# A mixture-of-experts stage: slot table by one-hot products on TensorE, and one expert fixed and dense

### What does this kernel compute?

```python
def hierarchical_moe(h, w_grp, b_grp, w_exp, b_exp, w_gate, w_up, w_down):
    ...
    grp_logits = (t @ w_grp + b_grp).astype(jnp.float32)
    grp_prob = jax.nn.softmax(grp_logits, axis=-1)
    g_idx = jnp.argmax(grp_logits, axis=-1)
    p_grp = jnp.max(grp_prob, axis=-1, keepdims=True)
    exp_logits = (t @ w_exp + b_exp).astype(jnp.float32).reshape(-1, N_GROUPS, EXPERTS_PER_GROUP)
    in_grp = jnp.einsum('tg,tge->te', jax.nn.one_hot(g_idx, N_GROUPS, dtype=jnp.float32), exp_logits)
    top_logit, top_idx = lax.top_k(in_grp, TOP_K)
    weights = jax.nn.softmax(top_logit, axis=-1) * p_grp
    expert_id = g_idx[:, None] * EXPERTS_PER_GROUP + top_idx
    combine = ...   # T x 32: the two weights at the token's experts, else 0
    y = sum over experts e of  ((silu(t @ w_gate[e]) * (t @ w_up[e])) * combine[:, e]) @ w_down[e]
```

### What does the change do?

The slot table never goes to DRAM. DVE makes, for each of the four (token half, choice) groups, a one-hot of the slot in its block (128 wide) and a one-hot of the block times three values (output row, token, weight); four accumulating products on TensorE give the table in PSUM, and DVE copies it out. Expert 0 is taken out of the ranking and computed for all 256 tokens from hT, with weight zero where a token does not use it; its three chunks are loaded during the output stage, once the mixers' buffers are free, and its products are put among the router's steps. 31 experts are left in 18 blocks, in another order: two-block, pair, quad, single; the last item is a quad. The fill of the gather buffers moves from GpSimd to ScalarE.

```diff
...
-            large = [(n,) for n in range(8)]
-            medium = [(8 + 2 * n, 9 + 2 * n) for n in range(4)]
-            small = [tuple(range(16 + 4 * n, 20 + 4 * n)) for n in range(4)]
-            items = [x for n in range(4) for x in (large[2 * n], small[n], large[2 * n + 1], medium[n])]
-            items = [x for n in range(4) for x in (large[2 * n], small[n], large[2 * n + 1], medium[n])]
+            NOWHERE = 65536.0
+            STAT = 0
+            NTWO, NONE, NPAIR = 3, 7, 15
+            NRANK = NEXP - 1
+            big = [(n,) for n in range(NTWO)]
+            one = [(n,) for n in range(NTWO, NONE)]
+            pair = [(NONE + 2 * n, NONE + 2 * n + 1) for n in range(4)]
+            quad = [tuple(range(NPAIR + 4 * n, NPAIR + 4 * n + 4)) for n in range(4)]
+            items = [x for n in range(3) for x in (big[n], pair[n], quad[n], one[n])] + [one[3], pair[3], quad[3]]
+            chunks = [("st", kind, None) for kind in "ABD"] + [(r, kind, ranks) for ranks in items for kind in "ABD" for r in ranks]
...
-            mo_pe = Steps(sem(L + "moe_pe"), ["lg", "rank", ("X", 0)] +
+
+            mo_pe = Steps(sem(L + "moe_pe"), ["lg", ("sA", 0), "rank", ("sB", 0), ("sA", 1), ("sB", 1), "table", ("sH", 0), ("sD", 0),
+                                              ("sH", 1), ("X", 0), ("sD", 1)] +
-            mo_ac = Steps(sem(L + "moe_act"), ["e0", "e1", ("xa", 0)] +
+            mo_ac = Steps(sem(L + "moe_act"), ["e0", "e1", "fill", ("ssilu", 0), ("ssilu", 1), ("shh", 0), ("shh", 1), ("xa", 0)] +
-            mo_dv = Steps(sem(L + "moe_dve"), ["blank", "x0", "x1", "M", ("ord", 0), "slot", ("ord", 1), ("ord", 2), ("ord", 3), "ent",
-                                               ("xd", 0)] +
+            mo_dv = Steps(sem(L + "moe_dve"), ["x0", "x1", "M", ("ord", 0), ("ord", 1), "hot", ("ord", 2), ("ord", 3), "slot",
+                                               ("sh", 0), ("sh", 1), ("sy", 0), ("xd", 0), ("sy", 1)] +
-            stream.append(lambda sp, out_pe=out_pe: out_pe.wait(sp, ("mm", 1, 1)))
...
+            def load_static(sp, layer=layer, load_chunk=load_chunk, STAT=STAT):
+                for n in range(3):
+                    load_chunk(sp, n, *(io[f"w_{what}{layer}"][STAT] for what in ("gate", "up", "down")))
+
+            def load_experts(sp, layer=layer, mo_pe=mo_pe, mo_dv=mo_dv, order=order, chunks=chunks, NRAW=NRAW, load_chunk=load_chunk,
...
                 for n, (r, kind, ranks) in enumerate(chunks):
+                    if r == "st":
+                        continue
                     if n >= NRAW:
                         was, what, of = chunks[n - NRAW]
-                        mo_pe.wait(sp, ({"A": "GA", "B": "G", "D": "D"}[what], final_block[of]))
+                        if was == "st":
+                            mo_pe.wait(sp, ("s" + what, 1))
+                        else:
+                            mo_pe.wait(sp, ({"A": "GA", "B": "G", "D": "D"}[what], final_block[of]))
...
+            release_ring(L + "mixers")
+            stream.append(load_static)
+            stream.append(lambda sp, out_pe=out_pe: out_pe.wait(sp, ("mm", 1, 1)))
...
                     mo_ac.mark(A.activation(rr[:, 66:68], rr[:, 66:68], ACT.Exp), "e1")
+                    for q in range(NXR):
+                        ins = A.copy(xr[q], HN[:, 0, :])
+                    mo_ac.mark(ins, "fill")
+                    for t in range(NT):
+                        mo_pe.wait(e, ("sB", t))
+                        mo_ac.mark(A.activation(sg[t], PS[:, 4 + t, 0:FE], ACT.Silu), ("ssilu", t))
+                    for t in range(NT):
+                        mo_pe.wait(e, ("sH", t))
+                        mo_ac.mark(A.copy(hTs[t], PS[:, 6, t * FE:t * FE + FE].rearrange("p (f s) -> p f s", f=2)), ("shh", t))
                     x_half(0)
...
+                    mo_ac.wait(e, "e0")
+                    c(V.tensor_reduce(rr[:, 4:6], v(8, 8), AX, ALU.add))
+                    mo_ac.wait(e, "e1")
+                    c(V.tensor_copy(odds, rr[:, 66:68]))
+                    V.reciprocal(gate2, rr[:, 4:6])
+                    c(V.tensor_scalar_add(least, odds, 1.0))
+                    c(V.reciprocal(least, least))
+                    c(V.tensor_tensor(weight[:, :, 0], least, gate2, ALU.mult))
+                    c(V.tensor_tensor(weight[:, :, 1], weight[:, :, 0], odds, ALU.mult))
...
                     ranked(0)
+                    ranked(1)
...
-                    mo_dv.mark(V.scalar_tensor_tensor(at, sa, float(NBLK), sb_, ALU.mult, ALU.add), "slot")
-                    for n in (1, 2, 3):
-                        ranked(n)
...
-                    e.wait_ge(s_tab, 16 * 6)
+                    c(V.tensor_scalar(sb_u, su, 7, None, ALU.logical_shift_right))
+                    c(V.tensor_copy(sb_f, sb_u))
+                    mo_ac.wait(e, "fill")
+                    e.wait_ge(s_xrow, 16)
+                    V.tensor_tensor(hot_block, bc(iota[:, 0:NBLK], 1, NA), bc(sb_f, 2, NBLK), ALU.is_equal)
+                    c(V.scalar_tensor_tensor(sa_f, sb_f, -float(P), low, ALU.mult, ALU.add))
+                    V.tensor_tensor(hot_slot, bc(iota, 1, NA), bc(sa_f, 2, P), ALU.is_equal)
+                    mo_dv.mark(V.tensor_tensor(hot_values, bc(hot_block, 2, 3), bc(values, 3, NBLK), ALU.mult), "hot")
+                    ranked(2)
+                    ranked(3)
+                    for f, total_of in ((2, ws), (0, srow)):
+                        c(V.tensor_tensor(product2, own[:, :, :, STAT].rearrange("p t j -> p (t j)"), values[:, :, f], ALU.mult))
+                        c(V.tensor_reduce(total_of, product2.rearrange("p (t j) -> p t j", t=NT), AX, ALU.add))
+                    c(V.tensor_scalar(slost, srow, 0.0, NOWHERE, ALU.is_equal, ALU.mult))
+                    c(V.scalar_tensor_tensor(swhere, srow, -1.0, slost, ALU.add, ALU.add))
+                    mo_pe.wait(e, "table")
+                    V.tensor_copy(weight_of, PS[:, 7, 2 * NBLK:3 * NBLK])
+                    c(V.tensor_scalar(lost, PS[:, 7, 0:2 * NBLK], 0.0, NOWHERE, ALU.is_equal, ALU.mult))
+                    mo_dv.mark(V.scalar_tensor_tensor(where, PS[:, 7, 0:2 * NBLK], -1.0, lost, ALU.add, ALU.add), "slot")
+                    for t in range(NT):
+                        mo_ac.wait(e, ("ssilu", t))
+                        mo_dv.mark(V.scalar_tensor_tensor(hmid[t], PS[:, 4 + t, FE:2 * FE], ws[:, t:t + 1], sg[t], ALU.mult, ALU.mult),
+                                   ("sh", t))
+                    for t in range(NT):
+                        if t:
+                            x_half(0)
+                        mo_pe.wait(e, ("sD", t))
+                        mo_dv.mark(V.tensor_tensor(yb[t], PS[:, 2 * t:2 * t + 2, :].rearrange("p n d -> p (n d)"), MOD[:, 5, :], ALU.mult),
+                                   ("sy", t))
...
                     def gate_up(i):
                         b, ranks, first = blocks[i]
                         mo_ac.wait(e, ("xa", i))
                         mo_dv.wait(e, ("xd", i))
+                        if i == 0:
+                            mo_dv.wait(e, ("sy", 0))
...
+                    def static_part(kind, t):
+                        mo_pe.mark(gate_up_part(kind, ("st",), 4 + t, hT[:, :, t * P:(t + 1) * P]), ("s" + kind, t))
                     mo_pe.mark(router_logits(e, 1), "lg")
+                    static_part("A", 0)
                     mo_dv.wait(e, "M")
                     T_.matmul(PS[:, 1, 0:2 * NEXP], before, mine.rearrange("p t x -> p (t x)"), start=True, stop=True)
                     mo_pe.mark(T_.matmul(PS[:, 1, 2 * NEXP:4 * NEXP], ones, mine.rearrange("p t x -> p (t x)"), start=True, stop=True),
                                "rank")
+                    static_part("B", 0)
+                    static_part("A", 1)
+                    static_part("B", 1)
+                    mo_dv.wait(e, "hot")
+                    for a in range(NA):
+                        ins = T_.matmul(PS[:, 7, 0:3 * NBLK], hot_slot[:, a, :], hot_values[:, a].rearrange("p f b -> p (f b)"),
+                                        start=a == 0, stop=a == NA - 1)
+                    mo_pe.mark(ins, "table")
+                    mo_dv.wait(e, ("sh", 0))
+                    mo_pe.mark(flip_hidden(0), ("sH", 0))
+                    mo_ac.wait(e, ("shh", 0))
+                    mo_pe.mark(down_part(("st",), 0, hTs[0]), ("sD", 0))
+                    mo_dv.wait(e, ("sh", 1))
+                    mo_pe.mark(flip_hidden(1), ("sH", 1))
                     turn(0)
+                    mo_ac.wait(e, ("shh", 1))
+                    mo_pe.mark(down_part(("st",), 2, hTs[1]), ("sD", 1))
                     for i in range(NBLK):
...
                     e.dma_start(x_rows.rearrange("(t p) d -> p t d", p=P), HN).then_inc(s_xrow, 16)
-                    c(nc.gpsimd.memset(xr_all, 0.0))
-                    mo_dv.wait(e, "blank")
-                    whole = table.rearrange("(p n) w -> p (n w)", p=P)
```

(125 more changed lines are left out.)

43 lines of the change are left out of this document (8 added, 35 removed).

### What does the profiler show before the change?

The page is one execution under the profiler, slowest core; times in us unless marked ns, Lnnn a source line. Parts: engine busy times, 40 slices in busy tenths (PEclk is TensorE's granted clock), DMA queues, the critical chain, the costliest instruction groups (busy, mean ns, idle before and its releaser), DMA issues. The chain is left out here.

```text
span 2536.0 us, 44419 instructions
## 1 busy us (share of the span) xinstructions
PE 2250.5 (89%) x17488; PEld 1685.1 (66%) x17488; DVE 1335.7 (53%) x2499; ACT 861.5 (34%) x1576; POOL 128.4 (5%) x159
## 2 busy tenths in 40 slices
PE   6998999999799999999999989967977699669775
PEld 3884999967368999999999969733433297334322
DVE  3675667546996666666666666641211376412112
ACT  3453444321395444444444445511100155101001
POOL 1000000000000000000000000011110010111110
PEclk9998999999799999999999989988998899879998
DMA  8236000056796555655555565037999750279995
GB/s 309 100 109 225 3 3 3 3 215 225 267 294 216 188 188 184 189 185 188 185 188 189 182 259 194 31 104 272 395 398 400 280 221 35 99 268 396 392 389 202
DMA packets 154701, 518.16 MB, mean 204 GB/s; under 512 B 21943, under 2 KB 24167, under 8 KB 149687
## 3 DMA queue, kind: packets, MB, share of 16 engines
q1 hardware_dynamic: 138526, 489.87, 53.9%
q0 software_dynamic: 16032, 26.25, 3.1%
HBM read 523.22 MB, written 24.28 MB: 216 GB/s over the span
## 5 line engine op out<-in xcount | busy, mean ns | idle before, releaser
L254 PE MATMUL PS<-over,over 128*128 128x256 f32 (+1 forms) x2080 | 675.4, 325 | 9.6 <-ACT ring L717 3.0
L255 PE MATMUL PS<-over,over 128*128 128x256 f32 (+1 forms) x2080 | 674.7, 324 | 0.0
L256 PE MATMUL PS<-over,over 128*128 128x256 f32 (+1 forms) x2080 | 673.2, 324 | 0.0
L254 PEld LDWEIGHTS PS<-over,over 128*128 128x128 f32 x2080 | 398.3, 192 | 44.4 <-issue 5.9
L255 PEld LDWEIGHTS PS<-over,over 128*128 128x128 f32 x2080 | 398.2, 191 | 31.1 <-issue 0.5
L256 PEld LDWEIGHTS PS<-over,over 128*128 128x128 f32 x2080 | 397.5, 191 | 31.2
L2039 DVE TENSOR_TENSOR over<-ring,over 128x1024 fp32r<-128x1024 f32 x256 | 312.9, 1223 | 110.0 <-ACT over L2035 110.0
L3230 PE MATMUL PS<-ring 128*32 128x512 f32 (+2 forms) x1120 | 293.8, 660 | 65.8 <-DMA ring<-in_w_up 61.4
L2035 ACT CAST over<-ring 128x1024 fp32r<-128x1024 f32 x256 | 267.6, 1046 | 179.7 <-PE PS L256 176.8
L3230 PEld LDWEIGHTS PS<-ring 128*32 128x32 f32 (+2 forms) x1120 | 106.1, 153 | 228.2 <-issue 219.5
L3200 DVE SCALAR_TENSOR_TENSOR ring<-PS,ring 128x256 f32<-128x256 f32 x38 | 18.4, 484 | 339.7 <-ACT ring L3076 339.7
(11 more groups left out here) (500 smaller groups left out, 2697.3 us busy)
## 6 DMA issues: line engine op xcount, KB each, us to landing
ring<-in_mod_w SPq DMA_DIRECT2D x64, 1024.0 KB, 5.7
ring<-in_peer_u SPq DMA_DIRECT2D x128, 512.0 KB, 3.4
ring<-in_peer_v SPq DMA_DIRECT2D x128, 512.0 KB, 4.1
ring<-in_w_gate SPq DMA_DIRECT2D x128, 512.0 KB, 12.5
ring<-in_w_up SPq DMA_DIRECT2D x128, 512.0 KB, 16.9
ring<-in_w_down SPq DMA_DIRECT2D x64, 1024.0 KB, 18.6
ring<-in_w_in SPq DMA_DIRECT2D x12, 2048.0 KB, 11.1
ring<-in_dn_w SPq DMA_DIRECT2D x8, 2048.0 KB, 8.6
```

Of the source, the lines that this page charges most:

```text
L254: nc.tensor.matmul(out, lhs[0], rhs[0], start=start, stop=False)
L255: nc.tensor.matmul(out, lhs[0], rhs[1], start=False, stop=False)
L256: return nc.tensor.matmul(out, lhs[1], rhs[0], start=False, stop=stop)
```

### What were the times without the change?

| what | value |
|---|---|
| median of 3 runs | 2537.97 us (2537.52 to 2547.31) |
| profiled execution: time, span | 2538.2 us, 2536.0 us |
| busy share of the span: PE, DVE, ACT, POOL | 89%, 53%, 34%, 5% |
| gate and up products (L3230): busy, idle before | 293.8 us, 65.8 us (61.4 of it for in_w_up) |
| transposes of gathered rows (L3238): busy, idle before | 43.1 us, 69.2 us for the gathered rows |
| DMA queue of the weights, whole program | 489.87 MB, 53.9% of 16 engines |

### Faster or slower?

Change in run time: -2.5%.

The kernel after takes 2476.53 us (median of 4 runs, 2471.2 to 2481.84), the kernel before beside it 2538.14 us: 0.9751 of it, 95% interval 0.9725 to 0.9778, or 61.6 us less. The forecast was 2494 us, 44 us less.

The account below looks back on a forecast made before the run. The weight queue was taken to set the expert stage's end. Per layer, 10 us of stall, 7.7 us for 3 MB and 3 us of table traffic made 21 us, twice 42; forecast 2494 us, range 2466 to 2524.

Parts of the forecast that it names:

- the queue sets the end: Expert stage from 1780 us on: the weight queue sets the end, with a DMA share of 1.03 at 411 GB/s.
- the 3 MB are worth 7.7 us a layer: Fixed expert's weights, moved to where the queue is nearly idle (47 GB/s, 1650 to 1700): 7.7 us saved a layer.
- the stall comes from buffers that a late PE holds: Weight queue, 1740 to 1780: 16 full buffers of 1 MB, used by a late PE; stall about 8 instead of 18.5 us.
- how far the first block moves: Start of routed work: first gather at about 1711 instead of 1721.34, first routed block at 1724 instead of 1731.
- Stall and table traffic: Weight queue, each layer: 10 us from less stall, and 3 us from competing table traffic between 1700 and 1720.
- the first weights of the stage come 1 us later: Start of the expert stage: the first order group comes about 1 us later.
- the way to slower: Fixed products at granted 0.50 take 40 us, first routed block past 1735, each layer loses 8 us: 2554 us; slower 0.05.
- the path through DRAM: Slot table before the first gather: products and some ten small DVE operations replace 17 us of scatters and read-back wait.

### Why the prediction had the direction and fell 18 us short of the size

**The main cause.** The kernel became 61.6 us faster (2538.14 to 2476.53 us), and the largest part of it, 28 us, is that the first rows are gathered earlier: the slot table no longer goes through DRAM, so that the first routed block starts 12.5 us earlier in layer 0 (33.5 instead of 46.0 us after the stage's start, which is the store of the normalised rows) and 13.6 us earlier in layer 1. The weight queue, which sets the end, had stood with its 16 buffers full until that block and half of the next had run (SP's wait of 14.4 us); from 1740 to 1780 it moved 222 and 207 GB/s in layer 0, and moves 331 and 402 now. With nothing but a DRAM round trip of 9 KB put back before the first gather the kernel took 2500.82 us, where it would take 2473 on that chip: 28 us of the gain, a stall of 17.2 us in layer 0 where 4.0 were left, and the first block again at 45.3 us. The second part is the fixed expert's weights, loaded in the stage before: with 3 MB a layer put back on the queue it took 2488.32 us, 15 us more. The new order of the items counts for little: putting the four-expert item back to second place gave 2480.89 us, and the new order alone in the old kernel 2533.41 against 2536.0 us, both within or near the measurement's uncertainty. With the round trip, the 3 MB and the old order all back it took 2526.38 us against 2477.88 for the kernel after and 2539.0 for the kernel before; the last 12.6 us are not separated by a run, and their cause stays open.

**Right: the queue sets the end, and the 3 MB are worth 7.7 us a layer.** The prediction priced the fixed expert's 3 MB at 7.7 us, 15.4 us in two layers; putting 3 MB a layer back on the queue cost 15 us.

**Right: the stall comes from buffers that a late PE holds.** The one-for-one price shows it. The kernel after was profiled twice. Against the second profile, the round trip of 9 KB moved the first block from 32.8 to 45.3 us after the stage's start in layer 0 and from 31.1 to 45.4 in layer 1, by 12.5 and 14.3 us, and the two stages became 12.6 and 14.0 us longer. Against the first profile the block moved by 11.8 and 11.9 us, and the stages became 12.2 and 9.9 us longer.

**Mis-sized: how far the first block moves.** The prediction put the first gather at about 1711 and the first routed block at 1724 instead of 1731, 7 us earlier, and so 10 us less stall in a layer. The gather came at 1708.93, although the stage began 1.7 us later, and the block at 1720.68: 12.5 us earlier from the stage's start. With the first gather delayed by the round trip and nothing else changed, 14 us a layer came back, and from before to after the queue's loss from 1740 to 1780 had fallen by 14.9 us. This term, 10 us where about 14 were measured, accounts for some 8 of the 18 us that the forecast was short. Both starts had been estimated instead of summed from rows. Of the fixed expert's last products only the second tile's 3.60 us (from 1717.24) stood between the gathered rows and the first block; the first tile's 3.70 us (from 1709.35) ran while the rows were awaited.

**The other terms.** The terms add up to 42 us, while the forecast takes off 44. Stall and table traffic were to give 13 us a layer (10 and 3). Between 10 and 100 us after the stage's start the DMA engines moved 291 GB/s in layer 0 before, and 371 and 374 in the two profiles after; at 407 GB/s that is 18 us (layer 1: 288, 367 and 377, 17.5 and 19.7 us). With the 7.7 us for the 3 MB that makes 25 to 27 us of the 28 to 33 by which the stages became shorter. The remaining 3 to 5 us a layer arise later in the stage, where the sum had no term; how much of them the new order or having one block fewer gives is not separated, and no run shows the 3 us of table traffic by themselves. The prediction also let the first weights of the stage come 1 us later; they came 11.5 us after its start in the first profile and 9.2 in the second, against 11.6 before.

**Left out: a PE that is warm when the routed blocks begin.** In the kernel before the PE idled 34.0 us at a granted clock of 0.50 (1.2 GHz), and the first block's 16 products took 9.87 us; after, the fixed expert's products fill most of that time (granted clock 1.00 from 1700 to 1720 in one profile, which is 2.4 GHz, and 0.95 in the other) and the same 16 take 7.03 us. So the second block, for which the buffers also wait, moved by 15.4 us (57.6 to 42.2), more than the first. The sum had no term for it; the 3 us between the two moves may be part of the 12.6 us that stay open, but no run shows it alone.

**Did not happen: the way to slower.** The fixed products were to run at half clock, 40 us instead of 20, and push the first block past 1735. In the profile with a low clock the first eight took 6.03 us instead of 3.68, but the next 24 ran in 10.52 us, with the clock at 1.00 from 1700 on. A wait does bring the low clock back: with the round trip put in, the PE waited 13.4 us for the first rows, the granted clock was 0.79 from 1720 to 1740, and the second tile's last eight products took 5.22 us instead of 3.60, but the first block still ran in 7.03. The two tiles cost about 24 us of PE work (6.03 + 10.52 + 3.70 + 3.60 us), most of it while the router's steps or the gather were awaited. Some was in the way: the table's one-hots were ready at 1703.20, and their products began at 1706.39, behind the last of the 24.

**The round trip's price.** The prediction took the path through DRAM from the trace: 17.4 us from the first scatter to the gather. The write and the read of 9 KB that were put back cost waits of 4.90 and 6.57 us while the DMA engines moved 388 GB/s. The Trainium skill, page "DMA: Bandwidth & Descriptors", section "Anatomy of one DMA — SWDGE (gpsimd) path", gives a small transfer a nearly constant cost of about 2.0 us; in this trace, beside a full queue, it is about two and a half and over three times that. By that page the two trips would be an estimated 4 us together, a third of what they took here.

### What carries over to other kernels?

When a stream of weights sets the end, look in the windows for the stretch where it is not at full rate, and ask which buffer it waits for and what the holder of that buffer waits for in turn: here a table of 38 KB, made and moved by engines that look unimportant on the page. A small table that goes through DRAM beside a saturated queue is paid in waits, not in bytes; one-hot products and a copy out of PSUM replace it where the PE is idle anyway. Bytes that need no routing decision can be loaded in a stage that leaves the queue idle, and give back their time on the queue (here 15 us for 3 MB in each of two layers).

### What was not expected of the hardware?

The granted clock in the few us at the stage's start differs between executions of one program: in the kernel after the same 16 router products took 3.00 us in one profile (granted clock 0.93 from 1650 to 1700) and 1.98 us in the other (1.00), with the same work ahead of them, and the first gather came 2.7 us later for it. The Trainium skill, page "TensorE: Matmul & The Clock Gate", part 1, says that the number of slow products at a kernel's start varies between runs of one kernel; these two profiles agree, for the start of a stage within one. What counted is what reached the first routed block. In layer 0 the execution with the early gather lost most of its lead again, since the second tile's last eight products took 5.24 us there instead of 3.60: the block came 0.7 us earlier, and the stage was 0.4 us shorter (289.0 against 289.4). In layer 1 the block came 2.4 us earlier and the stage was 4.1 us shorter (288.3 against 292.4).

A round trip of 9 KB between SBUF and DRAM held GpSimd for 12.6 us (1703.65 to 1716.23) while the DMA engines moved 388 GB/s.
